# Prefix-sum rows instead of a product with a triangle, in the state-space chunks of a three-block model

## The edit

The exponents no longer come from TensorE. The sums over each chunk up to a token, which `dec_sum` has made already in bank 3, are copied with their sign turned (`dtmp`), turned by one transposition (`cs_turn`), stored to DRAM as rows (`cs_rows`), and loaded again per chunk as a row that is the same in all 128 partitions: into `csb` (in the place of `mt`) for even chunks, into the end of `xh`'s place (`late_rows`) for odd ones. `ssd_steps` then takes, per head, the absolute value of row plus column on ScalarE, in place, and `ssd_exp` the exponential of its negative. The steps of chunk 0 stand between the two halves of the last gate tile on ScalarE. The row load stands on SP's queue ahead of the chunk's `f`.

Moved besides: `xd` and `xe` to GpSimd, all 16 calls ahead of the next panel's split; the state's decay behind the gate on VectorE; `ssd_direct` ahead of `ssd_turn_b` on TensorE; `dec`, with its table load, behind the first `xt` on ScalarE; `bt` behind the square; the masking of `lt` into four parts, each of which intra waits for by itself.

```diff
+            late_rows = sb("late_rows", [P, KT, T], F32, st)
...
-            mt = sb("mt", [P, SSD_HEADS, P], F32, st)
+            csb = sb("csb", [P, SSD_HEADS, P], F32, st)
...
+        cs_rows = dram("cs_rows", [P, P])
...
+        cs_turned = msum[:, 0:P]
...
+        def rows_of(c, pairs):
+
+            if c % 2:
+                return late_rows[:, pairs, T - 2 * P:T]
+            return csb[:, :, :].rearrange("p (k a) t -> p k (a t)", a=2)[:, pairs, :]
...
+                def sums_load(c):
+                    sp.dma_start(rows_of(c, slice(0, KT)),
+                                 cs_rows.rearrange("(c k a) t -> c k (a t)", c=CHUNKS, a=2)[c:c + 1].broadcast_to(
+                                     [P, KT, 2 * P])).then_inc(S(f"csb_in{c % 2}"), 16)
+
                 for c in range(CHUNKS):
+                    if c == 0:
+                        sp.wait_ge(S("cs_stored"), 16)
+                        sp.wait_ge(S("pc_ready"), KT)
+                        sums_load(0)
+                    if c == 1:
+                        sp.wait_ge(S("unit_done"), (units("z_last") + 4).value())
+                        sums_load(1)
+                    if c >= 2:
+                        sp.wait_ge(S("lt_ready"), 4 * (c - 1))
+                        sums_load(c)
...
+            def ssd_weigh_x(c):
+
+                pool.wait_ge(S("xt_ready"), c + 1)
+                if c:
+                    pool.wait_ge(S("intra_done"), c)
+                else:
+                    pool.wait_ge(S("spilled0"), 16 * 20)
+                for q in range(2):
+                    mm = nc.gpsimd.tensor_tensor(heads(xd, q), heads(xt, q), per_head(dt[:, c, :], q), ALU.mult)
+                mm.then_inc(S("xd_ready"), 1)
+
+            def ssd_decay_x(c):
+
+                pool.wait_ge(S("xd_ready"), c + 1)
+                pool.wait_ge(S("dec_ready"), 1)
+                if c:
+                    pool.wait_ge(S("new_done"), c)
+                else:
+                    pool.wait_ge(S("spilled1"), 16 * 20)
+                for q in range(2):
+                    mm = nc.gpsimd.tensor_tensor(heads(xe, q), heads(xd, q), per_head(dec[:, 1, c, :], q), ALU.mult)
+                mm.then_inc(S("xe_ready"), 1)
...
+                if name == "ssd_out" and i is None:
+                    for c in range(CHUNKS):
+                        ssd_weigh_x(c)
+                        ssd_decay_x(c)
...
+                def cs_turn():
+                    pe.wait_ge(S("cs_kept"), 1)
+                    nc.tensor.transpose(banks[2][:, 0:P], dtmp[:, :, :].rearrange("p c h -> p (c h)"), M["ident"]
+                                        ).then_inc(S("dec_sum"), 1)
...
-                    tile_x(units("z_last") + 2 * m, panels("z_last") + m, between=lambda: s5_outputs(6 + m))
+                    def within_z():
+                        if m == 0:
+                            cs_turn()
+                        s5_outputs(6 + m)
+
+                    tile_x(units("z_last") + 2 * m, panels("z_last") + m, between=within_z)
...
-            def ssd_decays(c):
-
-                pe.wait_ge(S("mt_ready"), c + 1)
-                for q in range(4):
-                    if q == 1:
-                        pe.wait_ge(S("xt_ready"), c + 1)
-                    if q == 3:
-                        pe.wait_ge(S("lt_ready"), 4 * c + 1)
-                    nc.tensor.matmul(banks[seg_banks[q]][:, :], M["after"],
-                                     mt[:, 4 * q:4 * q + 4, :].rearrange("p h t -> p (h t)"),
-                                     start=True, stop=True).then_inc(S("seg_done"), 1)
...
-                pe.wait_ge(S("w_masked"), c + 1)
+                pe.wait_ge(S("xd_ready"), c + 1)
                 for hd in range(SSD_HEADS):
+                    if hd % 4 == 0:
+                        pe.wait_ge(S("w_masked"), 4 * c + hd // 4 + 1)
...
-                pe.wait_ge(S("dec_ready"), 1)
                 ssd_turn_x(0)
                 pe.wait_ge(S("s5_added"), KT)
                 ssd_scores(0)
-                ssd_decays(0)
                 ssd_turn_b(0)
+                pe.wait_ge(S("dec_ready"), 1)
...
                         ssd_scores(c + 1)
-                        ssd_decays(c + 1)
+                        ssd_direct(c + 1)
                         ssd_turn_b(c + 1)
-                        ssd_direct(c + 1)
...
             def ssd_steps(c, part):
 
-                act.wait_ge(S("da_ready"), 1)
-                if c:
-                    act.wait_ge(S("seg_done"), 4 * c)
+                act.wait_ge(S(f"csb_in{c % 2}"), (c // 2 + 1) * 16)
                 for hd in range(8 * part, 8 * part + 8):
-                    mm = A(mt[:, hd, :], M["upto"], ACT.Copy, scale=da[:, c, hd:hd + 1])
-                if part:
-                    mm.then_inc(S("mt_ready"), 1)
+                    row = rows_of(c, hd // 2)[:, hd % 2 * P:(hd % 2 + 1) * P]
+                    mm = A(row, row, ACT.Abs, bias=dtmp[:, c, hd:hd + 1])
+                    if hd % 4 == 3:
+                        mm.then_inc(S("lt_spans"), 1)
 
...
+                act.wait_ge(S("dec_sum"), 1)
+                A(dtmp[:, :, :].rearrange("p c h -> p (c h)"), banks[3][:, 0:P], ACT.Copy, scale=-1.0
+                  ).then_inc(S("cs_kept"), 1)
...
+                        if m == 1 and th == 0:
+                            for part in range(2):
+                                ssd_steps(0, part)
...
                     if m == 0:
-                        act.wait_ge(S("pc_ready"), KT)
-                        for part in range(2):
-                            ssd_steps(0, part)
                         y_store(6)
+                        act.wait_ge(S("dec_sum"), 2)
+                        A(cs_turned, banks[2][:, 0:P], ACT.Copy, scale=-1.0).then_inc(S("cs_kept"), 1)
+                        act.wait_ge(S("cs_kept"), 2)
+                        act.dma_start(cs_rows[:, :], cs_turned).then_inc(S("cs_stored"), 16)
+
+            def decays():
                 load_functions(EXP_AND_LN)
-                act.wait_ge(S("dec_sum"), 1)
                 A(dec[:, :, :, :].rearrange("p r c h -> p (r c h)"), banks[3][:, 0:3 * P], ACT.Exp
                   ).then_inc(S("dec_ready"), 1)
...
-                for q in range(4):
-                    act.wait_ge(S("seg_done"), 4 * c + q + 1)
-                    A(lt[:, 4 * q:4 * q + 4, :], banks[seg_banks[q]][:, :].rearrange("p (h t) -> p h t", t=P),
-                      ACT.Exp).then_inc(S("lt_ready"), 1)
+                for g in range(SSD_GROUPS):
+                    act.wait_ge(S("lt_spans"), 4 * c + g + 1)
+                    A(lt[:, 4 * g:4 * g + 4, :].rearrange("p (k a) t -> p k (a t)", a=2),
+                      rows_of(c, slice(2 * g, 2 * g + 2)), ACT.Exp, scale=-1.0).then_inc(S("lt_ready"), 1)
...
                 ssd_take_x(0)
+                decays()
                 ssd_exp(0)
...
+                    ssd_square(c)
+                    if c + 1 < CHUNKS:
                         ssd_take_b(c + 1)
-                    ssd_square(c)
...
-            def ssd_weigh_x(c):
-            def ssd_decay_x(c):
...
-                dve.wait_ge(S("lt_ready"), 4 * c + 4)
                 dve.wait_ge(S("sm_ready"), c + 1)
-                l4 = lt[:, :, :].rearrange("p (g h) t -> p g h t", g=SSD_GROUPS)
-                V.tensor_tensor(l4, l4, sm[:, :, :].unsqueeze(2).broadcast_to([P, SSD_GROUPS, 4, P]), ALU.mult
-                                ).then_inc(S("w_masked"), 1)
+                for g in range(SSD_GROUPS):
+                    dve.wait_ge(S("lt_ready"), 4 * c + g + 1)
+                    l4 = lt[:, 4 * g:4 * g + 4, :]
+                    V.tensor_tensor(l4, l4, sm[:, g, :].unsqueeze(1).broadcast_to([P, 4, P]), ALU.mult
+                                    ).then_inc(S("w_masked"), 1)
 
...
-            def ssd_state(c):
+            def ssd_state_decay(c):
                 for q in range(2):
                     mm = V.tensor_tensor(heads(state, q), heads(state, q), per_head(dec[:, 2, c, :], q), ALU.mult)
-                link(mm)
+                mm.then_inc(S("state_decayed"), 1)
+
+            def ssd_state_add(c):
+                dve.wait_ge(S("state_decayed"), c + 1)
                 dve.wait_ge(S("new_done"), c + 1)
...
-                ssd_weigh_x(0)
-                ssd_decay_x(0)
-                ssd_mask(0)
                 dve.wait_ge(S("y_stored"), (KT - 1) * S5_TAU * 16)
                 V.memset(state[:, :], 0.0).then_inc(S("state_ready"), 1)
                 V.tensor_tensor(dd[:, :, :], M["ident"].unsqueeze(1).broadcast_to([P, KT, P]),
                                 col("ssd_D_3", 0, KT).unsqueeze(2).broadcast_to([P, KT, P]), ALU.mult
                                 ).then_inc(S("dd_ready"), 1)
+                ssd_mask(0)
                 dve.wait_ge(S("state_ready"), 1)
                 ssd_weights(0)
                 for c in range(CHUNKS):
                     ssd_output(c)
-                    ssd_state(c)
```

(46 more changed lines are left out.)

## What the kernel has to compute

```python
def ssd_chunked(xs, dt, A, Bm, Cm):
    xd = (xs * dt[..., None]).reshape(b, c, CHUNK_3, H, P)
    a = (dt * A).reshape(b, c, CHUNK_3, H).transpose(0, 3, 1, 2)
    a_cs = jnp.cumsum(a, axis=-1)
    L_intra = jnp.exp(segsum(a))                # exp(sum of a over s < j <= t), 0 above the diagonal
    scores = einsum('bclhn,bcshn->bhcls', Ch, Bh) * L_intra
    y_diag = einsum('bhcls,bcshp->bclhp', scores, xd)
    decay_states = jnp.exp(a_cs[..., -1:] - a_cs)
    states = einsum('bclhn,bhcl,bclhp->bchpn', Bh, decay_states, xd)
    ...                                         # states carried from chunk to chunk
    y_off = einsum('bclhn,bchpn,bhcl->bclhp', Ch, prev_states, jnp.exp(a_cs))
    return y_diag + y_off
```

## Where the time went without the edit

| | |
|---|---|
| median of three runs | 3664.86 us (3663.85 to 3665.86) |
| the profiled execution | 3663.62 us |
| its span, first to last instruction | 3661.8 us |
| PE busy | 3540.2 us, 97% of the span |
| DVE busy | 2076.3 us, 57% |
| ACT busy | 973.1 us, 27% |
| POOL busy | 1101.3 us, 30% |
| mean granted TensorE clock | 0.987 of full speed |
| intra of chunk 0 starts | 3123.1 us |
| intra of chunk 7 starts | 3242.4 us |

### One profiled run, no edit

The page is one execution under the profiler, slowest core; times in us unless marked ns, Lnnn a source line. Parts: engine busy times, 40 slices in busy tenths (PEclk is TensorE's granted clock), DMA queues, the critical chain, the costliest instruction groups (busy, mean ns, idle before and its releaser), DMA issues. The chain is left out here.

```text
span 3661.8 us, 46114 instructions
## 1 busy us (share of the span) xinstructions
PE 3540.2 (97%) x18182; PEld 2880.2 (79%) x18182; DVE 2076.3 (57%) x2814; ACT 973.1 (27%) x1674; POOL 1101.3 (30%) x1069
## 2 busy tenths in 40 slices
PE   8999998899999999999999999899999999999998
PEld 6777775688888888888888888588878878787776
DVE  4564657624233236699945555644535697754564
ACT  4545446300000004311111101411222123652132
POOL 3122221233333333233332233033332234024332
PEclk9999999999999999999999999899999999999999
DMA  2000010211212111122222122221293224432211
GB/s 105 24 30 30 20 34 18 70 58 63 69 57 74 57 58 57 37 96 88 84 81 69 41 81 70 86 87 41 86 181 87 77 81 132 145 103 75 73 54 64
DMA packets 139241, 260.20 MB, mean 71 GB/s; under 512 B 45632, under 2 KB 87616, under 8 KB 136000
## 3 DMA queue, kind: packets, MB, share of 16 engines
q1 hardware_dynamic: 73360, 156.78, 14.8%
q10 hardware_dynamic: 65712, 101.10, 8.0%
HBM read 209.35 MB, written 46.14 MB: 70 GB/s over the span
## 5 line engine op out<-in xcount | busy, mean ns | idle before, releaser
L651 PE MATMUL bank<-xh,wh 128*128 128x512 f32 x3024 | 1193.3, 395 | 49.8 <-DVE xl L2213 13.6
L654 PE MATMUL bank<-xl,wh 128*128 128x512 f32 x3024 | 1182.7, 391 | 0.0
L655 PE MATMUL bank<-xh,wl 128*128 128x512 f32 x3024 | 1182.0, 391 | 0.0
L610 POOL CAST wh<-raw 128x512 fp32r<-128x512 f32 x528 | 350.5, 664 | 2357.7 <-PE bank L655 2186.5
L612 POOL TENSOR_TENSOR wl<-raw,wh 128x512 fp32r<-128x512 f32 x528 | 737.2, 1396 | 42.3
L651 PEld LDWEIGHTS bank<-xh,wh 128*128 128x128 f32 x3024 | 569.6, 188 | 187.2 <-issue 37.4
L655 PEld LDWEIGHTS bank<-xh,wl 128*128 128x128 f32 x3024 | 569.7, 188 | 122.0
L654 PEld LDWEIGHTS bank<-xl,wh 128*128 128x128 f32 x3024 | 570.1, 189 | 117.9 <-issue 0.7
L2479 DVE SCALAR_TENSOR_TENSOR bank<-apad,cols,bank 128x512 f32<-128x512 f32 x406 | 267.9, 749 | 0.0
L2195 DVE TENSOR_TENSOR h<-bank,h 128x512 f32<-128x512 f32 x240 | 165.5, 691 | 145.4 <-PE bank L655 144.7
L2310 DVE TENSOR_TENSOR_SCAN fb<-fb,own_key 128x256 f32<-128x256 f32 (+7 forms) x128 | 174.5, 1403 | 89.7 <-ACT ab L1514 89.6
(11 more groups left out here) (346 smaller groups left out, 4897.9 us busy)
## 6 DMA issues: line engine op xcount, KB each, us to landing
raw<-in_wstream SPq DMA_DIRECT2D x264, 512.0 KB, 3.5
spills<-spill ACTq DMA_DIRECT2D x38, 512.0 KB, 2.9
rawm<-in_mod_w ACTq DMA_DIRECT2D x12, 1024.0 KB, 4.8
gate_spill<-gates ACTq DMA_DIRECT2D x16, 512.0 KB, 2.6
tabs<-in_rope ACTq DMA_DIRECT2D x4, 2048.0 KB, 8.3
f<-spills SPq DMA_DIRECT2D x8, 1024.0 KB, 5.4
h<-in_x ACTq DMA_DIRECT2D x4, 1024.0 KB, 9.6
tabs<-gate_spill ACTq DMA_DIRECT2D x4, 1024.0 KB, 7.6
```

Of the source, the lines that this page charges most:

```text
L610: nc.gpsimd.tensor_copy(wh[:, slot, k], raw[:, slot, k]).then_inc(S("panel_high"), 1)
L651: mm = nc.tensor.matmul(o, lh, rh, start=start, stop=False, skip_group_check=shared)
L654: nc.tensor.matmul(o, lh, rl, start=False, stop=False, skip_group_check=shared)
L655: return nc.tensor.matmul(o, ll, rh, start=False, stop=stop, skip_group_check=shared)
```

## On the chip

New time over old: 1.0019, so close to no change.

The changed kernel takes 3670.75 us (median of 15 runs, 3666.37 to 3675.88) and the kernel before, beside it, 3664.84 (3658.42 to 3667.53): ratio 1.0019, 95% interval 1.0012 to 1.0026. In a second series the ratio is 1.0021 (1.0012 to 1.0030). It is slower by 6 to 8 us, and this can only just be told from no change. The forecast was 3676, "slower".

What follows compares the result with a forecast made beforehand. TensorE, busy 102.27 of 102.27 us, was taken to bound the loop. First steps +6.8, chunk 1's tile +9.6 and loop -5.2 gave +11.2 on 3663.62, or 3674.8; with 1.2 for the median, 3676 (range 3660 to 3686).

Steps and rivals of the forecast that it cites:

- TensorE's new wait: Way in, last gate tiles: `cs_turn` waits 4.3 us for ScalarE's copy, plus 1.5 at half clock; z_last 6.1 us late.
- The first steps: Way in, chunk 0: sums' chain through DRAM and 16 Abs steps delay turn_x(0); +6.8 us including z_last's delay.
- Chunk 1's tile: Way in, chunk 1: `f` lands behind the load of `h`, so turn_x(1) waits 8.1 us, then half clock; +9.6 us.
- The loop: Seven chunk periods fall from 17.05 to 16.3 us, GpSimd's x products delaying VectorE's state decay; -5.2 us.
- f(1) in time: Rival, way in: chunk 1's `f` arrives before turn_x(1), so the 9.6 us goes; 3666, chance 0.20.
- GpSimd not at the decay: Rival, loop: GpSimd's products miss the decay, period 15.2; `f` in time 3659, chance 0.12; late 3668, 0.08.
- Dearer products: Rival, loop: GpSimd's products cost 1.29 us or more, period 16.8, 3680; chance 0.10 shared with the clock falling.
- The clock inside the loop: Rival, loop: TensorE's clock falls after the 1.9 us gap before turn_b, 3688; chance 0.10 shared with costlier GpSimd products.

Runs made afterwards that it cites:

- the second profile: The changed kernel itself, unedited, profiled again in the second series beside the kernel before: 3670.08 us, ratio 1.0021.
- the early copy: Changed kernel with ScalarE's copy of the prefix sums into `dtmp` moved ahead of the last x tile's first tap and `y_spill` issues: 3664.55 us, ratio 1.0006.
- the sums ahead of y_store(6): Changed kernel with y_store(6)'s eight issues moved behind the copy and store of the turned sums on ScalarE: 3668.83 us, ratio 1.0014.
- the run of the four edits: Changed kernel with `h` loaded late in four parts, decay early, sums' copy early, sums' store ahead of y_store(6): 3642.60 us, ratio 0.9945 to the kernel before.
- the first experiment: Changed kernel with the 4 MB load of `h` split into four 1 MB loads behind the exponentials of chunks 2 to 5: 3662.03 us, ratio 0.9999.

## Afterwards

### Why the prediction was right, and where it was off

- **TensorE's new wait.** 3.48 us (and 3.35 again) against 4.3, because the eight issues ahead took 5.20 instead of 5.98; the half clock behind it cost 1.8 in s5_outputs(6) alone (3.95 against 2.15). The `xd` store leaves 6.7 us later after the arrival than in the earlier trace rows, and 5.2 in the second profile; 6.1 was forecast. Right.
- **The first steps.** This is the term that was mis-sized: +6.8 forecast at intra(0), +4.4 and +2.0 measured. From the `xd` store to turn_x(0) I summed 19.8 us; it took 16.7. y_store(6) took 4.13, not another 5.98, and the sums' store and load together 6.45, not 2.6 + 4.8. The order of the links was right, and the early copy and the sums ahead of y_store(6) show two of them on the path. From turn_x(0) to intra(0) 8.7 us against 8.6.
- **Chunk 1's tile.** The mechanism and the size held: +9.6 forecast, 10.4 taken away by loading `h` later. `f` landed at 3140.9 instead of 3143.3, since the `xe` store left 3.6 us earlier than summed; turn_x(1) was due 3.3 earlier, at 3131.9, and the wait is 9.11. The prediction laid the meeting of the two loads to `f`, held back by the row load and ScalarE's steps; of the 6.13 us by which their issues moved together, 4.89 are `h`'s.
- **The loop.** -0.88 a chunk against -0.75. The gaps are where the forecast put them. From the start of `ssd_new` to that of direct it took 5.07 us (5.08 forecast), and from there to turn_b 3.38 (3.66), since the decay pair took 2.13 and not 2.4; so the period came out at 16.17 and not 16.3. The 3 us between the masking of `lt` and intra were a wrong sum: masking ends at 3217.33, 1.14 us ahead of intra, which still costs nothing. The choice of 1.05 us for a GpSimd product was right for one that is alone (1.02 to 1.04). The decay was delayed by 0.84, and with x back on VectorE, without the collision, the period is 15.32, where I had worked out 15.2. By the Trainium skill ("SBUF — State Buffer", section "SBUF: two separate sides") the two take the shared ports in turn, each for a whole instruction; the rows agree, since the decay's second half ends 0.55 us after GpSimd's product, near its own 0.68, and GpSimd's 1.50 is its 1.04 and some two thirds of the decay's half.
- **The rivals.** f(1) in time: fell. GpSimd not at the decay: fell. Dearer products: fell; one that is alone took 1.02 to 1.04, neither 1.29 nor the estimate of 1.4, 1.5 times VectorE's 0.68. The clock inside the loop: fell; it is granted in full over six periods. That may be luck, because the gap is 1.32 and not the 1.9 of the forecast. In chunk 1 the clock fell behind a gap of 1.82 with the early copy, and of 2.13 with `h` in short packets (0.50 over the next 2.9 us), and stayed at full behind 1.75 in the run of the four edits; no run has such a gap in the steady loop.

Altogether +11.2 was forecast in the stage, 9.4 and 6.9 were found, and the two ratios give 7 and 8 us of time. The sum is nearer than its terms. At seven periods of -0.88 the loop gave -6.2 (-5.2 forecast) in both profiles, the first steps cost 4.4 and 2.0 (6.8), and what is left for chunk 1's tile is 11.2 and 11.1 (9.6): the errors have different signs and partly cancel, and that is luck.

### What to carry to other kernels

Taking work off the engine that bounds a loop is worth only the distance to the next chain: here 3.43 us were removed, 0.88 came back, and 1.81 more were to be had by moving one pair of VectorE products into an idle gap. A load that the next stage waits for must be looked at together with every long transfer that can start beside it on another queue, above all when the change lets that transfer start sooner: here the queue with the long packets took 97% of the bytes. The row load alone, with `h` out of the way, cost no wait for `f` (the first experiment). And a prologue pays each new link once in full, while a loop's gain is small per round: at seven rounds, price the way in first.

### What the runs showed of the hardware that was not expected

An instruction that issues a DMA can hold its engine for long: SP's issue of zf(1) took 14.51 us while `h` moved, and ScalarE's five issues of `h` in short packets 17.89; ahead of the loop the same kind of issue took 0.3 to 0.75. And the same wait does not always cost the same clock: behind waits of 3.48 and 3.35 us TensorE was granted 0.50 for 4 us and 0.70 over the next 4 in one execution of the changed kernel, and 0.57 for 4 us and then all of it in the other, which are 1.7 us apart at turn_x(0). The windows of the first, then of the other, from the end of the wait (the clock is the third number from the end):

```profile
3089.27:3093.30 4.03, 4.03 (x33) 3.81 (x33) 0.00 (x0) 1.37 (x2) 0.00 (x0) 0.50 0.49 160
3093.30:3097.30 4.00, 4.00 (x15) 3.08 (x14) 3.54 (x6) 0.00 (x0) 0.00 (x0) 0.70 0.00 1
```

```profile
3088.20:3092.20 4.00, 4.00 (x34) 3.65 (x34) 0.00 (x0) 1.38 (x2) 0.00 (x0) 0.57 0.49 164
3092.20:3096.20 4.00, 4.00 (x18) 3.31 (x19) 3.88 (x6) 0.00 (x0) 0.85 (x2) 1.00 0.01 2
```
